# Two decoder layers in fp32 on one core: the feed-forward input products as seven half-block products per pair of tiles instead of eight

**Trace summary.** One profiled execution on the slowest core, in us unless ns is written; L12 is line 12 of the kernel. 1 busy time (PEld: TensorE's weight loads), 2 busy tenths in 40 slices (PEclk: granted clock), 3 DMA queues, 4 the chain that ended last, 5 costly groups with the idle time before them and its releaser, 6 DMA issues.

```text
span 2629.4 us, 47578 instructions
## 1 busy us (share of the span) xinstructions
PE 2569.5 (98%) x18565; PEld 2454.6 (93%) x18565; DVE 1398.9 (53%) x1641; ACT 673.1 (26%) x1043; POOL 919.9 (35%) x528
## 2 busy tenths in 40 slices
PE   8999999999899999999998999999999999999998
PEld 7999999876788999999998999999987899999998
DVE  5555433887554755552366555434334675554336
ACT  3222112444333222221123222212133222221122
POOL 2343334112330434333333334343322334333342
PEclk9999999999999999999999999999999999999999
DMA  4222223223231232222222222223323332222221
GB/s 142 87 81 81 75 84 88 45 50 79 80 111 52 81 88 80 86 70 82 84 87 81 81 86 80 74 83 92 97 57 101 93 88 81 84 83 70 88 89 64
DMA packets 411262, 215.72 MB, mean 82 GB/s; under 512 B 40597, under 2 KB 408346, under 8 KB 411162
## 3 DMA queue, kind: packets, MB, share of 16 engines
q1 hardware_dynamic: 405158, 209.17, 27.9%
q10 hardware_dynamic: 2420, 3.37, 0.4%
q0 software_dynamic: 3584, 1.84, 0.4%
HBM read 206.57 MB, written 7.76 MB: 82 GB/s over the span
## 4 chain that ended last, share of the span: by engine, by line
PE 92%; DVE 5%; ACT 1%; issue 1%; DMA 0%; SPq 0%; DVEq 0%; ACTq 0%
PE ps L1972 27%; PE ps L1977 27%; PE ps L1974 27%; PE ps L899 2%; DVE st L517 1%; PE ps L813 1%; PE ps L775 1%; PE ps L764 1%; PE ps L1444 1%; PE ps L861 1%; PE ps L883 1%; PE ps L862 1%; PE ps L865 1%; PE ps L1456 1%; DVE PP L530 1%
## 5 line engine op out<-in xcount | busy, mean ns | idle before, releaser
L1622 POOL TENSOR_TENSOR wlo<-raw,whi 128x1024 fp32r<-128x1024 f32 (+3 forms) x383 | 830.9, 2170 | 1434.8 <-ACT whi L1662 1434.8
L1972 PE MATMUL ps<-xh,whi 128*128 128x320 f32 x3568 | 763.7, 295 | 8.0 <-DVE xl L1803 6.8
L1977 PE MATMUL ps<-xh,wlo 128*128 128x320 f32 x3568 | 760.6, 294 | 0.0
L1974 PE MATMUL ps<-xl,whi 128*128 128x320 f32 x3568 | 760.6, 294 | 0.0
L1662 ACT ACTIVATE whi<-raw 128x1024 fp32r<-128x1024 f32 (+3 forms) x383 | 366.4, 957 | 1485.2 <-PE ps L1977 1471.8
L1972 PEld LDWEIGHTS ps<-xh,whi 128*128 128x128 f32 x3568 | 546.3, 188 | 10.2 <-issue 4.8
L1977 PEld LDWEIGHTS ps<-xh,wlo 128*128 128x128 f32 x3568 | 546.6, 188 | 0.0
L1974 PEld LDWEIGHTS ps<-xl,whi 128*128 128x128 f32 x3568 | 544.9, 188 | 0.0
L1977 PE MATMUL ps<-uh,wlo 128*128 128x320 f32 (+1 forms) x1408 | 299.7, 294 | 0.0
L1974 PE MATMUL ps<-ul,whi 128*128 128x320 f32 (+1 forms) x1408 | 299.6, 294 | 0.0
L1972 PE MATMUL ps<-uh,whi 128*128 128x320 f32 (+1 forms) x1408 | 299.0, 293 | 0.0
(11 more groups left out here) (342 smaller groups left out, 2375.9 us busy)
## 6 DMA issues: line engine op xcount, KB each, us to landing
raw<-in_w_ffa_in SPq DMA_DIRECT2D x88, 512.0 KB
raw<-in_w_ffb_in SPq DMA_DIRECT2D x88, 512.0 KB
pages<-in_cache_ckv SPq DMA_DIRECT2D x128, 128.0 KB, 2.0
raw<-in_w_ffa_out SPq DMA_DIRECT2D x32, 384.0 KB
raw<-in_w_ffb_out SPq DMA_DIRECT2D x32, 384.0 KB
raw<-in_w_mlstm_in SPq DMA_DIRECT2D x24, 512.0 KB
raw<-in_w_ffa_out SPq DMA_DIRECT2D x32, 320.0 KB
raw<-in_w_ffb_out SPq DMA_DIRECT2D x32, 320.0 KB
```

The lines of the kernel that those rows point to most:

```text
L1622: pool.tensor_tensor(lo[:, 0:n, :], raw[:, p % RAW, 0:n, :], hi[:, 0:n, :].bitcast(F32), ALU.subtract).then_inc(wlo_ready, 1)
L1972: mm(out[:, t], hi[:, n, :], xh_n[:, t], start=first and n == 0, stop=False)
L1974: mm(out[:, t], hi[:, n, :], xl_n[:, t], start=False, stop=False)
L1977: ins = mm(out[:, t], lo[:, n, :], xh_n[:, t], start=False, stop=end)
```

**Starting point.**

| | us |
|---|---|
| measured, median of 3 runs | 2635.42 (2631.83 to 2636.64) |
| span of the profiled execution (no other time of it is given) | 2629.4 |
| TensorE busy | 2569.5 (98%) |
| VectorE busy | 1398.9 (53%) |
| GpSimd busy | 919.9 (35%) |
| ScalarE busy | 673.1 (26%) |
| mean granted TensorE clock | 0.990 |

**Computes.**

```python
def swiglu(h, w_in, w_out):
    a, b = jnp.split(h @ w_in, 2, axis=-1)
    return (jax.nn.silu(a) * b) @ w_out
...
    x = x + 0.5 * swiglu(rmsnorm(x, g_ffa[i]), w_ffa_in[i], w_ffa_out[i])
    h = rmsnorm(x, g_mix[i])
...
    x = x + 0.5 * swiglu(rmsnorm(x, g_ffb[i]), w_ffb_in[i], w_ffb_out[i])
    gate = jax.nn.sigmoid(rmsnorm(x, g_ple[i]) @ w_ple_gate[i])
    x = x + gate * (ps[g][i] @ w_ple_proj[i])
```

**Change tried.** Each pair of column tiles (one of `a`, one of `b`) and the 576 tokens are seen as two by two blocks: contraction halves (4 chunks each) and token halves (`HT` = 288 columns). The pair is computed by seven products of half blocks, each 4 chunks x 3 matmuls of 288 columns, 84 matmuls in place of 96. They need sums and differences of weight blocks (`g2`, `g3`), built for each pair, and of activation blocks (`xT`), built once for each feed-forward block. Of a pair, GpSimd makes the remainder (lower part) of the first weight block; VectorE makes the sums and the other three remainders; ScalarE makes the four upper parts and copies partial sums between PSUM banks. For the first pair of each part, GpSimd makes the sums and all remainders.

The activations now take the place of part of `uh`, `ul`, so each feed-forward block runs in three parts of 8, 8 and 6 pairs; after each part its output products (8 tiles of one panel) are added to `x`. The input of the per-layer gate has buffers of its own (`xh2`, `xl2`). The entries from the mixers, from the embedding and from layer 0's gate build the activation blocks chunk by chunk.

```diff
@@ -34,7 +34,9 @@
 UNIT = 112
 RAW, SPLIT = 4, 2
 NEG = -1e30
-FF_PARTS = [(0, 6), (6, 12), (12, 17), (17, 22)]
+PARTS = [(0, 8), (8, 16), (16, 22)]
+HT = T // 2
+HALVES = (slice(0, HT), slice(HT, T))
 
...
@@ -1627,13 +1729,49 @@
                     for k, n in enumerate(counts):
                         lower(P0[name] + k, i * len(counts), n)
 
-            sizes = [b - a for a, b in FF_PARTS]
+            def first_lower(part, i):
+                s, g = part.slot(i), part.g0 + i
+                pool.wait_ge(g_hi, 4 * g + 1)
+                pool.tensor_tensor(wlo[:, s, :, :], raw[:, 2 * part.half(i), :, :], whi[:, s, :, :].bitcast(F32),
+                                   ALU.subtract).then_inc(first_lo, 1)
+
+            def first_pair(part):
+                g, h, rw = part.g0, 2 * part.half(0), raw_pair(part, 0)
+                first_lower(part, 0)
+                if part.q:
+                    pool.wait_ge(w_done, 7 * g)
+                for s in (h, h + 1):
+                    pool.wait_ge(raw_ready[s], part.loaded(0, s))
+                pool.tensor_tensor(flat_g(g2f, 0), rw[:, 0:4:3, :], rw[:, 2:3, :].to_broadcast([P, 2, 512]),
+                                   ALU.add).then_inc(first_sum, 1)
+                pool.wait_ge(first_sum, 4 * part.k + 1)
+                pool.tensor_scalar(flat_g(g2f, 0), flat_g(g2f, 0), -1.0, None, ALU.mult).then_inc(first_sum, 1)
+                pool.wait_ge(first_sum, 4 * part.k + 2)
+                pool.tensor_tensor(flat_g(g3f, 0)[:, 0, :], flat_g(g2f, 0)[:, 1, :], rw[:, 0, :],
+                                   ALU.subtract).then_inc(first_sum, 1)
+                pool.wait_ge(g_hi, 4 * g + 2)
+                pool.wait_ge(first_sum, 4 * part.k + 3)
+                pool.tensor_tensor(flat_g(g2l, 0), flat_g(g2f, 0), flat_g(g2h, 0).bitcast(F32), ALU.subtract).then_inc(first_lo, 1)
+                pool.tensor_tensor(flat_g(g3f, 0)[:, 1, :], rw[:, 1, :], flat_g(g3f, 0)[:, 0, :],
+                                   ALU.subtract).then_inc(first_sum, 1)
+                pool.wait_ge(g_hi, 4 * g + 3)
+                pool.wait_ge(first_sum, 4 * part.k + 4)
+                pool.tensor_tensor(flat_g(g3l, 0), flat_g(g3f, 0), flat_g(g3h, 0).bitcast(F32), ALU.subtract).then_inc(first_lo, 1)
+                pool.wait_ge(g_hi, 4 * g + 4)
+                pool.tensor_tensor(g4l[:, :, :].rearrange("p c m -> p (c m)"), rw[:, 3, :],
+                                   g4h[:, :, :].rearrange("p c m -> p (c m)").bitcast(F32), ALU.subtract).then_inc(first_lo, 1)
...
+
+            def ffn(f, norm, last_upper):
+                for part in PART[f]:
+                    for i in range(part.n):
+                        g, more = part.g0 + i, i + 1 < part.n
+                        A, C, B, D_ = [ps[:, part.bank(i) + k, 0:HT] for k in range(4)]
+                        if i:
+                            fourth_upper(part, i)
+                        copied(part, i, 1, 1, B, A)
+                        if i:
+                            u_upper(part, i - 1)
+                        if g:
+                            act.wait_ge(w_act, 2 * g - 1)
+                        copied(part, i, 2, 2, p5[:, :], D_)
+                        if more:
+                            first_upper(part, i + 1)
+                        else:
+                            act.wait_ge(w_done, 7 * (g - 1) + 4)
+                            upper(part.p, 0, part.n)
+                        copied(part, i, 3, 3, C, B)
+                        if more:
+                            second_upper(part, i + 1)
+                        if i == 0 and part.q == 0 and f:
+                            root(norm, D, bank=1)
+                        if more:
+                            third_upper(part, i + 1)
+                        copied(part, i, 4, 5, D_, B)
+                        if i == 0 and part.q == 0 and not f:
+                            root(norm, D, bank=1)
+                        act.wait_ge(w_act, 2 * g + 2)
+                        if g:
+                            act.wait_ge(w_ub, g)
+                        act.activation(sA[:, :], tA[:, :], ACT.Silu).then_inc(silu_done, 1)
...
+            def second_sums(part, i):
+                g, rw = part.g0 + i, raw_pair(part, i)
+                for s in (0, 1):
+                    s += 2 * part.half(i)
+                    dve.wait_ge(raw_ready[s], part.loaded(i, s))
+                if g > 1:
+                    dve.wait_ge(w_done, 7 * (g - 2) + 5)
+                dve.scalar_tensor_tensor(out=flat_g(g2f, i), in0=rw[:, 0:4:3, :], scalar=-1.0,
+                                         in1=rw[:, 2:3, :].to_broadcast([P, 2, 512]), op0=ALU.mult,
+                                         op1=ALU.subtract).then_inc(g_sum, 1)
+
+            def third_sums(part, i):
+                g, rw = part.g0 + i, raw_pair(part, i)
+                if g > 1:
+                    dve.wait_ge(w_done, 7 * (g - 2) + 6)
+                dve.wait_ge(g_sum, part.blocks(i, 1))
+                dve.tensor_tensor(flat_g(g3f, i)[:, 0, :], flat_g(g2f, i)[:, 1, :], rw[:, 0, :],
+                                  ALU.subtract).then_inc(g_sum, 1)
+                dve.wait_ge(g_sum, part.blocks(i, 2))
+                dve.tensor_tensor(flat_g(g3f, i)[:, 1, :], rw[:, 1, :], flat_g(g3f, i)[:, 0, :],
+                                  ALU.subtract).then_inc(g_sum, 1)
+
+            def second_lower(part, i):
+                dve.wait_ge(g_hi, 4 * (part.g0 + i) + 2)
+                dve.tensor_tensor(flat_g(g2l, i), flat_g(g2f, i), flat_g(g2h, i).bitcast(F32), ALU.subtract).then_inc(g_lo, 1)
+
+            def third_lower(part, i):
+                dve.wait_ge(g_hi, 4 * (part.g0 + i) + 3)
+                dve.wait_ge(g_sum, part.blocks(i, 3))
+                dve.tensor_tensor(flat_g(g3l, i), flat_g(g3f, i), flat_g(g3h, i).bitcast(F32), ALU.subtract).then_inc(g_lo, 1)
+
+            def fourth_lower(part, i):
+                dve.wait_ge(g_hi, 4 * (part.g0 + i) + 4)
+                dve.tensor_tensor(blocks(g4l), raw_pair(part, i)[:, 3, :], blocks(g4h).bitcast(F32),
+                                  ALU.subtract).then_inc(g_lo, 1)
+
+            def gated(part, i):
+
+                g, b = part.g0 + i, part.bank(i)
+                dve.wait_ge(silu_done, g + 1)
+                dve.wait_ge(w_done, 7 * (g + 1))
+                dve.tensor_tensor(two(ub), ps[:, b + 3:b + 1:-1, 0:HT], two(sA), ALU.mult).then_inc(w_ub, 1)
+
+            def u_lower(part, i):
+                dve.wait_ge(uh_done, part.g0 + i + 1)
+                dve.tensor_tensor(ul[:, i, :], ub[:, :], uh[:, i, :].bitcast(F32), ALU.subtract).then_inc(u_ready, 1)
+
+            def activated(part, i):
+
+                g, b = part.g0 + i, part.bank(i)
+                dve.wait_ge(w_done, 7 * g + 6)
+                dve.wait_ge(w_copied, 4 * g + 4)
+                bc = ps[:, b + 1:b + 3, 0:HT]
+                dve.tensor_tensor(bc, bc, p5[:, :].rearrange("p (s t) -> p s t", s=1).to_broadcast([P, 2, HT]),
+                                  ALU.add).then_inc(w_act, 1)
+                dve.wait_ge(w_act, 2 * g + 1)
+                dve.tensor_tensor(two(tA), ps[:, b:b + 2, 0:HT], two(r), ALU.mult).then_inc(w_act, 1)
+
+            def ffn(f, nxt):
+                for part in PART[f]:
+                    for i in range(part.n):
+                        more = i + 1 < part.n
+                        if more:
+                            second_sums(part, i + 1)
+                        if i:
+                            gated(part, i - 1)
+                            fourth_lower(part, i)
+                        if more:
+                            third_sums(part, i + 1)
+                        if i:
+                            u_lower(part, i - 1)
+                        if more:
+                            second_lower(part, i + 1)
+                            third_lower(part, i + 1)
+                        if i == 0 and part.q == 0:
+                            rms()
+                        activated(part, i)
+                    gated(part, part.n - 1)
+                    u_lower(part, part.n - 1)
+                    ffn_out(part, nxt)
...
+
+            def x_second(f, k, y):
+
+                g = gn[:, GCOL[FFNS[f]] + 4 + k:GCOL[FFNS[f]] + 5 + k]
+                dve.wait_ge(x_lo, 16 * f + 4 + 2 * k)
+                dve.tensor_scalar(y[:, :], x[:, 4 + k, :], g, None, ALU.mult).then_inc(x_f, 1)
+                dve.wait_ge(x_f, 20 * f + 3 * k + 9)
+                dve.tensor_tensor(xTf[:, k, 2, :], y[:, HT:T], xTf[:, k, 2, :], ALU.subtract).then_inc(x_f, 1)
+                dve.wait_ge(x_f, 20 * f + 3 * k + 10)
+                dve.tensor_tensor(xTf[:, k, 1, :], xTf[:, k, 1, :], y[:, HT:T], ALU.subtract)
+                dve.tensor_tensor(xTf[:, k, 0, :], xTf[:, k, 2, :], y[:, 0:HT], ALU.subtract).then_inc(x_f, 1)
...
+
+            def x_blocks(f, c):
+
+                if c < 4:
+                    x_first(f, c)
```

(169 more changed lines are left out.)

462 lines of the change are left out of this document (296 added, 166 removed).

**Estimate beforehand.** TensorE was taken to bound the input stages. The terms summed to 2635 - 139 + 45 + 85 + 25 = 2651 us, lowered a little to 2645 us as waits can overlap; range 2575 to 2705 us.

**Effect.** The edit cost 4.5% of the run time.

The changed kernel takes 2753.24 us (2750.26 to 2755.14) against 2633.62 us for the kernel before (2629.67 to 2636.64), four runs each: slower by 4.5%, ratio 1.0452, 95% interval 1.0436 to 1.0467. That is 120 us, and it lies 48 us above the end of the forecast range. The profiled run took 2755.14 us, with a span of 2753.4 us.

What follows compares the result with a forecast made beforehand.

Steps and rivals of the forecast that it cites:

- 12.64 us becomes 11.05 us, if TensorE stays the bound: Input stages, each pair: twelve matmuls fewer shorten it from 12.64 to 11.05 us, 139 us off over 88 pairs.
- VectorE stretches the pair to 11.6 us, 45 us return: Steady pairs: VectorE's ops, gaps and exclusion with GpSimd make a pair 11.1 to 12.4 us, likely 11.6; 45 us return.
- the rival stated in the forecast: GpSimd's op falls into VectorE's waits, pairs 11.05 us, first-pair waits about 5 us: about 2575 us; faster by over 0.2%: 0.40.
- TensorE waits about 7 us at twelve parts, 85 us: First pair of each part: GpSimd's chain of about 16.5 us makes TensorE wait about 7 us twelve times, 85 us.
- six-chunk tiles and building the activation blocks, about 25 us: Six-chunk output tiles (4.7 us) carry about 6 us of VectorE work, and activation blocks delay each entry: about 25 us.
- The low end of the range: Whole kernel: about 2575 us, faster, with pairs at 11.05 us and first-pair waits of only about 5 us.

**Why the prediction was wrong.**

The forecast was 2645 us, slightly slower, with 2705 us as its upper end; 2753 us was measured. The direction held, on a forecast that gave it little more than an even chance (0.53); the size didn't. Two steps of the sum failed: the halved clock had no term and costs about 50 us, and the term of 25 us for six-chunk tiles and block entries stood for more than twice as much. A third error, 45 us for VectorE that were hardly lost, hid part of this.

**The main cause.** The 12 matmuls saved in each pair gave what they should: a steady pair takes 11.15 us in place of 12.64 us, 131 us over 88 pairs. More than that is lost where the feed-forward blocks are cut into parts. At the start of each of the twelve parts TensorE waits for a chain of ops that GpSimd works off alone for the first pair's weights (sums, sign, two remainders; 2.4 to 2.8 us for each 1024 elements), begun only when the last output panel starts. The trace shows 90.1 us of waits for the two remainders, and TensorE's clock at half for a while with them. With that chain cut to a few columns in 8 of the 12 parts the kernel took 2664.4 us in place of 2753.2 us: 89 us, 11.1 us a part. At the same price twelve parts would cost 133 us (an estimate), as much as the whole saving. With all of the work kept and only the sums of the chain made before the last output panel, the kernel took 2698.8 us, 54 us less.

**The step "12.64 us becomes 11.05 us, if TensorE stays the bound" was right.** It is 11.15 us.

**The step "VectorE stretches the pair to 11.6 us, 45 us return" was wrong**, though it erred towards a slower kernel. VectorE and GpSimd do exclude each other: an SBUF op of VectorE took 2.00 us beside GpSimd and 1.21 us alone, and 1024 and 512 elements took the 1.21 and 0.68 us that were estimated. But GpSimd's op fell into a stretch in which VectorE had to wait for ScalarE anyway (1.81 us idle before it), and VectorE still waited 0.25 us for TensorE at the end of the pair. The condition of the rival stated in the forecast, that GpSimd falls into VectorE's waits, came true, yet not its time. The Trainium skill, GPSIMD Engine Reference, section Specifications, says that VectorE's instructions with two SBUF inputs contend with GpSimd for an interface to SBUF. The trace agrees, with the 2.00 and 1.21 us.

**The step "TensorE waits about 7 us at twelve parts, 85 us" was right, and missed what goes with it.** The two waits at a part start inside a block are 5.5 and 1.9 us, close to the 7 us, for a chain of 17.3 us where 16.5 were forecast; over twelve parts they sum to 90.1 us. With them comes the halved clock, for which the forecast had no term: with the waits of 8 parts gone, 60 us of idle time and 29 us more disappeared. That the clock follows the idle time was shown by running 638 extra matmuls in the waits of eleven parts: the clock in a window around a part start rose from 0.87 to 1.00, and the time fell by 13 us in spite of them. The price in all, worked out from how far apart the matmuls start at either clock (0.24 against 0.13 us), is an estimate: 73 us in the changed kernel against 20 us in the one before, 53 us more. The Trainium skill, TensorE: Matmul & The Clock Gate, section HAM oscillation, describes the same pattern, a TensorE that waits for data and restarts at 1.2 GHz. It counts half of the throttled time as lost. Worked out by that rule, an estimate, the 167 us more at half clock would cost 84 us. The trace doesn't agree: it gives 53 us, since TensorE is idle for about 60 of the 220 us at half clock.

**The step "six-chunk tiles and building the activation blocks, about 25 us" was mis-sized.** The six-chunk output tiles alone cost 42 us: with the parts in the order 6, 8, 8, and so 8-chunk tiles (6.4 us) in the last output stage, the kernel took 2711.6 us. VectorE needs 6.28 us a tile against 4.8 us of matmuls. The forecast had both numbers, and 8 tiles x 1.3 us x 4 blocks makes 42 us as well, but that the figures meet is luck: only 21.6 us of it was idle time, and as much again came with the clock. The other half of the term, the block entries, was too small as well: with the chain short in 8 parts, the parts in the order 6, 8, 8 and the activations 32 bytes higher, all in one kernel, TensorE still waits 28.0 us for ScalarE's copies between PSUM banks, most of it at the entries.

**The low end of the range**, 2575 us, was said to come from pairs at 11.05 us and first-pair waits of 5 us; with the forecast's own terms that sums to 2635 - 139 + 60 + 25 = 2581 us, which changes nothing.

**A term that nothing in the rows announced.** With the activations 32 bytes further on the kernel took 2742.8 us, 10.5 us less (7 us when each is compared with the kernel before as measured beside it, barely clear of noise): matmuls of 320 and 256 columns start every 0.1333 us on average in the changed kernel and every 0.1312 us in the shifted one.

**What stays open.** Once the chain was short in 8 parts, the last stages had eight-chunk tiles and the 32 bytes were back, the kernel took 2617.1 us, still some 115 us above what the saved matmuls alone would give (2634 - 131 = 2503 us). By its page TensorE is idle for 137.0 us, 77 us more than in the kernel before, and the clock is at half for about 105 us in place of 53. The waits are 30.8 us for GpSimd's chain at the four block entries, 28.0 us for ScalarE's PSUM copies, most of them at the entries too, and the first feed-forward product starts 8.6 us later than in the kernel before (28.5 against 19.9 us). What share of this belongs to the activation blocks was not tried by itself.

**What to carry to other kernels.**

When a stage is cut into parts, price its first step by itself. A chain that the steady state hides behind another engine stands alone at each part start, on whichever engine is slowest at it, and it must be begun before the last step of the stage ahead, which needs buffers that are free by then. A wait of TensorE of several microseconds costs more than its length: here 60 us of such waits took about 30 us more with them, as the clock was at half behind them. In a table of parts, put the shortest one where the least work of the other engines hangs on each tile.

**What the runs showed of the hardware that was not expected.**

- The place of the moving operands in SBUF shifts the pace of fp32r matmuls. At the changed kernel's addresses matmuls of 320 and 256 columns start 0.149 and 0.117 us apart; with 32 bytes more, about 0.145 and 0.118 us (means 0.1333 and 0.1312 us). Matmuls of 288 columns on the `xA` blocks went from 0.1325 to 0.1333 us. Two placements were run, on two chips, so which multiple of bytes counts is not known.
- GpSimd's multiplication of a tile by a constant (2.77 us for 1024 elements) is no cheaper than its sum of two tiles (2.40 us).
- Idle TensorE filled with matmuls that nobody reads kept the clock at 1.00 around a part start and made the whole kernel 13 us faster.
- Time at the half clock costs less than half of itself where TensorE waits in it: 108 us less of it (220 to 112) took 31 us off TensorE's busy time.
